# A hybrid SSM and attention encoder block on eight cores: five small rows and the positions loaded in the first stage

## What was changed

The five rows and the positions get their buffers outside stage_ssd, in the scope that also holds hT, and a semaphore that lives through both stages. SP issues their six loads in stage_norm, behind the last load of x and ahead of weight tile 4. stage_ssd takes the buffers from there, and its two waits for 96 stand where they stood, on the new semaphore.

```diff
@@ stage_norm, block.sync
             for p in range(4, TT):
                 load_x(p)
+            for small, at_row, width in keep["small_rows"].values():
+                sp.dma_start(small[:], ap["rows"][at_row:at_row + width].partition_broadcast(P)).then_inc(keep["small_in"], 16)
+            sp.dma_start(keep["positions"][:], ap["positions"]).then_inc(keep["small_in"], 16)
             for n in range(4, LAST + RAW):
                 w.load(sp, n)
@@ stage_ssd
-        dtb_row, alog_row = sb("dtb_row", [P, 2 * HEADS]), sb("alog_row", [P, 2 * HEADS])
-        a_exp = alog_row
-        kvn_row, qn_row, freq_row = sb("kvn_row", [P, KVR]), sb("qn_row", [P, QR]), sb("freq_row", [P, RH])
+        dtb_row, alog_row, freq_row, kvn_row, qn_row = (keep["small_rows"][n][0] for n in ("dtb", "alog", "freq", "kvn", "qn"))
+        a_exp, pos = alog_row, keep["positions"]
...
-        pos = sb("positions", [P, TT], I32)
...
-        rows_in, group_in, gate_in = sem("ssd_rows_in"), [sem(f"group_rows_in{s}") for s in range(2)], sem("gate_bias_in")
+        rows_in, group_in, gate_in = keep["small_in"], [sem(f"group_rows_in{s}") for s in range(2)], sem("gate_bias_in")
@@ stage_ssd, block.sync
-            sp.dma_start(dtb_row[:], ap["rows"][R_DTB:R_ALOG].partition_broadcast(P)).then_inc(rows_in, 16)
...
-            sp.dma_start(pos[:], ap["positions"]).then_inc(rows_in, 16)
@@ build
                 keep["hT"] = [sb(f"hT_{n}", [P, KT, HC], F32R, hidden) for n in ("hi", "lo")]
+                keep["small_rows"] = {n: (sb(f"{n}_row", [P, width], scope=hidden), at_row, width) for n, at_row, width in (
+                    ("dtb", R_DTB, 2 * HEADS), ("alog", R_ALOG, 2 * HEADS), ("freq", R_FREQ, RH), ("kvn", R_KVN, KVR), ("qn", R_QN, QR))}
+                keep["positions"], keep["small_in"] = sb("positions", [P, TT], I32, hidden), sem("small_rows_in")
```

## The computation

```python
h = rms_norm(x, norm_mix_pre)
proj = h @ w_in            # z | x,B,C | dt | q latent | kv latent | rope key | gates
# branch A: centred depthwise conv of 5 taps, SiLU, one chunked state-space scan
# per direction (8 groups, chunks of 128), D skip, gate SiLU(z), grouped norm
dt_f = softplus(dt_raw[..., :32] + dt_bias_fwd); a_f = -exp(a_log_fwd)
dt_b = softplus(dt_raw[..., 32:] + dt_bias_bwd); a_b = -exp(a_log_bwd)
y_ssm = y @ w_ssm_out
# branch B: latent attention, 16 heads
q = rms_norm(q_lat, q_a_norm) @ w_q_b; kv = rms_norm(kv_lat, kv_a_norm) @ w_kv_b
ang = positions[..., None] * inv_freq   # rotary angles
y_mla = attn @ w_mla_out
x = x + rms_norm((g_ssm * y_ssm + g_mla * y_mla) @ w_out, norm_mix_post)
x = x + rms_norm(square(relu(rms_norm(x, norm_mlp_pre) @ w_up)) @ w_down, norm_mlp_post)
```

## Baseline

| | us |
|---|---|
| median of 3 runs | 802.64 |
| lowest and highest run | 800.62 and 804.68 |
| the profiled execution | 806.82 |
| its span, slowest core (core 0) | 804.9 |
| its span, fastest core (core 5) | 790.6 |
| TensorE busy on core 0 | 740.5 (92%) |
| VectorE busy | 609.5 (76%) |
| ScalarE busy | 424.1 (53%) |
| GpSimd busy | 194.1 (24%) |

### Profiler output for the unedited kernel

One profiled execution on the slowest core, in us unless ns is written; L12 is line 12 of the kernel. 1 busy time (PEld: TensorE's weight loads), 2 busy tenths in 40 slices (PEclk: granted clock), 3 DMA queues, 4 the chain that ended last, 5 costly groups with the idle time before them and its releaser, 6 DMA issues. The chain is left out here.

```text
span 804.9 us, 10283 instructions; the slowest of 8 cores (790.6 to 804.9 us)
## 1 busy us (share of the span) xinstructions
PE 740.5 (92%) x3824; PEld 615.9 (77%) x3824; DVE 609.5 (76%) x781; ACT 424.1 (53%) x616; POOL 194.1 (24%) x271
## 2 busy tenths in 40 slices
PE   3999999999999999999999997997899997499996
PEld 3997788888888888888888766885677775278885
DVE  4643998788797777967878586787687776589996
ACT  5634255644434334344443555765576654378874
POOL 1000122507152171522716581200212210100000
PEclk9999999999999999999999998999999999799999
DMA  8725113121303212052131367449010008999993
GB/s 249 227 51 151 53 53 104 53 106 53 98 28 105 72 53 99 28 157 73 53 99 35 103 189 237 135 133 297 4 53 26 2 0 251 318 339 319 341 318 125
DMA packets 29585, 104.40 MB, mean 130 GB/s; under 512 B 3936, under 2 KB 4320, under 8 KB 29408
## 3 DMA queue, kind: packets, MB, share of 16 engines
q1 hardware_dynamic: 28512, 100.61, 40.0%
q0 software_dynamic: 1024, 3.15, 1.5%
HBM read 102.17 MB, written 1.57 MB: 129 GB/s over the span
## 5 line engine op out<-in xcount | busy, mean ns | idle before, releaser
L189 DVE TENSOR_TENSOR w_lo<-w_raw,w_hi 128x1024 fp32r<-128x1024 f32 x117 | 150.1, 1311 | 66.3 <-ACT w_hi L185 65.7
L199 PE MATMUL proj<-hT_hi,w_hi 128*128 128x512 f32 x384 | 154.9, 403 | 3.8 <-DVE w_lo L189 2.6
L185 ACT ACTIVATE w_hi<-w_raw 128x1024 fp32r<-128x1024 f32 x117 | 120.1, 1056 | 61.4 <-PE proj L201 33.3
L200 PE MATMUL proj<-hT_lo,w_hi 128*128 128x512 f32 x384 | 151.7, 395 | 0.0
L201 PE MATMUL proj<-hT_hi,w_lo 128*128 128x512 f32 x384 | 150.9, 393 | 0.0
L739 DVE SCALAR_TENSOR_TENSOR conv_sum<-conv_in,vec,conv_sum 128x1024 f32<-128x1024 f32 x96 | 129.4, 1348 | 3.4
L199 PEld LDWEIGHTS proj<-hT_hi,w_hi 128*128 128x128 f32 x384 | 72.2, 188 | 20.6 <-DVE w_lo L189 3.0
L201 PEld LDWEIGHTS proj<-hT_hi,w_lo 128*128 128x128 f32 x384 | 72.2, 188 | 16.6
L200 PEld LDWEIGHTS proj<-hT_lo,w_hi 128*128 128x128 f32 x384 | 72.3, 188 | 15.4
L524 POOL TENSOR_TENSOR conv_in<-conv_in,vec 128x14 f32<-128x14 f32 x48 | 12.3, 257 | 240.4 <-ACT conv_in L631 240.4
L682 ACT ACTIVATE conv_sum<-conv_sum 128x1024 f32<-128x1024 f32 x24 | 25.5, 1061 | 81.9 <-DVE conv_sum L739 81.9
(11 more groups left out here) (378 smaller groups left out, 1762.1 us busy)
## 6 DMA issues: line engine op xcount, KB each, us to landing
w_raw<-in_stream SPq DMA_DIRECT2D x123, 512.0 KB, 5.1
w_raw_more<-in_stream SPq DMA_DIRECT2D x50, 512.0 KB, 16.3
n_x<-in_x SPq DMA_DIRECT2D x8, 512.0 KB, 9.0
group_rows<-in_rows POOLq DMA_DIRECT2D x8, 256.0 KB, 4.3
scratch_y<-y_off POOLq DMA_DIRECT2D x8, 128.0 KB, 3.3
probs<-scratch_y SPq DMA_DIRECT2D x1, 1024.0 KB, 8.1
n_row<-in_rows SPq DMA_DIRECT2D x1, 512.0 KB, 7.5
gate_ssm<-in_rows SPq DMA_DIRECT2D x1, 512.0 KB, 7.0
```

What stands on the lines that cost most here:

```text
L185: self.nc.scalar.activation(self.hi_of(n)[:], self.raw_of(n)[:], ACT.Copy).then_inc(self.hi_done, 1)
L189: self.nc.vector.tensor_tensor(self.lo_of(n)[:], self.raw_of(n)[:], self.hi_of(n)[:].bitcast(F32), ALU.subtract).then_inc(self.lo_done, 1)
L199: pe.matmul(out, a[0], b[0], start=start, stop=False)
L200: pe.matmul(out, a[0], b[1], start=False, stop=False)
```

## Measured

Run time stayed within half a per cent, down by 0.4%.

| | before | changed |
|---|---|---|
| median of 20 runs | 802.65 | 799.77 |
| the profiled execution's slowest core, span | 804.9 | 797.3 |

The ratio of the changed kernel to the one before is 0.996, with a 95% interval of 0.9946 to 0.9974: 3.2 us less (2.1 to 4.3). Some executions here are slower by 2 to 10%, with a lower granted clock on some cores (0.85 on two of them where 865.84 us were timed), and all ratios leave these out. The two spans differ by more, 7.6 us, but each is of one execution, in which the cores end 14.3 us apart before and 11.5 in the changed kernel; the ratio is the measure.

What follows compares the result with a forecast made beforehand. TensorE was taken as the bound, stopped by VectorE and ScalarE waiting for six loads behind a barrier. Core 0's 1.98 + 1.18 + 0.03 = 3.2 us, from the median 802.64, gave 799.4 us, range 796.0 to 803.2.

Steps and rivals of the forecast that it cites:

- The chain from the loads to TensorE: State-space stage's start: six loads behind a barrier idle VectorE (10.89 us) and ScalarE, and 1.72 us reach TensorE.
- First wait: TensorE ahead of tile 8 on core 0: 1.72 us idle, to go whole, worth 1.98 us.
- second wait: TensorE ahead of tile 11 on core 0: 0.92 us idle, to go as well, worth 1.18 us.
- The overlap and the slow restart: Extra cost of each TensorE stop: 0.16 us of lost overlap between matmuls plus 0.10 for the later follower.
- Third wait: TensorE ahead of segments: 1.24 us idle, to stay at 1.21 behind ScalarE's copy of unit 0; 0.03 us booked.
- The other cores: Same stage: core 1 gains 2.3 us, core 4 gains 4.6, including 1.7 of work lost to its lower clock.
- The six loads in the first stage: Issued ahead of tiles 4 to 8, they make these 3.9 to 10.2 us later; no cost booked.
- the cover: First stage, 40 to 52 us: 12 us of quiet DMA engines before tile 4 is read, to hide the lateness.
- The fifth rival: First stage: the six loads take longer, tile 4 is late, TensorE stops about 8 us; 807.4 us, chance 0.02.
- The lead is used up at 137 us: VectorE's 9.5 us lead ends by its 2.56 us wait for POOL at 137.17; from there it follows TensorE.
- second case: Later waits such as the 0.84 at 231.76 also clear and a core keeps its clock; 796.9 us, chance 0.10.
- The third and fourth: Tail: third, earlier cores wait for the same bytes, 802.6 us, chance 0.12; fourth, crowding costs up to 6.6, 806.0, 0.06.

Runs made afterwards that it cites:

- The early turn: Changed kernel with TensorE turning unit 0 ahead of unit 2's product in slot 2; ratio to the kernel before 0.9949, the second time 0.9965.
- the runs with 18 and 48: Changed kernel with 18 or 48 more small loads, read by nothing, ahead of weight tile 4; ratios to the kernel before 1.0026 and 1.0488.

## Afterwards

### Why the prediction was right, and where it was off

- **The chain from the loads to TensorE** held, link by link. L754 was forecast within a microsecond of the barrier and idled 0.90 us; putting the loads back brought the waits back. Segments came at 99.24 us and not at the forecast 100.2, because this execution also reached the stage 1.07 us earlier; that is no part of the gain.
- **First wait**, 1.98 us for core 0, and **second wait**, 1.18: both gone, and with the third's 0.03 the sum of 3.19 stands against 44.42 - 41.27 = 3.15 measured on core 0. The overlap and the slow restart, 0.26 for each wait, were needed: the two idle times alone are 2.64.
- **Third wait**: forecast to stay at 1.21 with b_tok as its releaser, and it did. The early turn shows that the copy of that turn was its whole cause.
- **The other cores**: 2.3 for core 1 (measured 2.28) and 4.6 for core 4 (measured 4.20). The term that was off is the clock's 1.7 us: with 2.86 for the wait, 1.3 is left for it. The share of 0.21 was read as if TensorE had worked through the whole stretch at the lower level, but part of it was the wait itself: the clock on core 4 was at the lower level from about 75.5 us, and work began again at 75.87. Over all cores the gains are 2.2 to 4.2, with 3.0 in the mean.
- **The six loads in the first stage** cost nothing, as booked, and SP's six issues took 2.8 us and not 3.9. The lateness of 3.9 to 10.2 us was too large as well: on core 0 the DMA engines fell quiet near 40.5 us instead of 38.5, in an execution that runs 1.07 us earlier, so about 3 us of lateness. The Trainium skill's 2.0 us for one DMA (DMA: Bandwidth & Descriptors, Anatomy of one DMA) is stated for loads that GpSimd issues and is mostly the wait for the receipt of the last byte, so it gives no reason to lay six of them end to end. And the reading of the cover was wrong in kind. It took a quiet DMA share for room; a queue of small broadcasts is full at a share of 0.06. Behind six more loads the cover held, behind 18 more it did not. The fifth rival had its mechanism right (tile 4 late, TensorE idle ahead of it), and the ring order of the Trainium skill (DMA: Bandwidth & Descriptors, Queues, rings and completion order) is what the runs with 18 and 48 show: the tiles issued behind the small loads arrived behind them. The sum did not hang on it.
- **The lead is used up at 137 us**: the step named the wrong place for it. In the changed kernel VectorE waits 2.56 us for POOL at 130.40, 6.8 us earlier than at 137.17, though TensorE is 4.2 earlier (3.15, and 1.07 by the barrier); a wait for POOL is no proof that VectorE follows TensorE. From 164.32 us (168.63 before) VectorE is 4.3 earlier, as TensorE is. TensorE's next wait on core 0 came as forecast, 0.83 us at 227.47 against 0.84 at 231.76, with no new one between. That the gain passes on to the end of the stage is shown by the barrier: 438.1 to 435.2 us.
- **The rivals**: of the second case the later wait did not go, since that 0.84 stayed; a core that had lost its clock did keep it, which the sum for core 4 had already counted. The third and fourth, in the tail, ask for longer tails: they took 133.6 to 137.2 us after (135.8 in the mean) and 134.2 to 140.8 before (137.5). That is one execution of each, so it speaks against them without excluding a small part. The timed ratio leaves no room for them beyond its interval.

### What to carry to other kernels

A semaphore that counts several loads makes the first reader wait for the last of them; look who needs which, and whether the head of a stage stands behind a queue that the stage before has just filled. To cost the wait, walk from the idle engine to the one that bounds the time, and count the overlap and the restart behind each stop. For a place where loads are to hide, count the transfers ahead of the next needed one and how long each takes; the busy share of the DMA engines says little about small broadcasts.

### What was not expected of the hardware

- One load that spreads 64 bytes over 128 partitions occupied the queue for 1.17 us while the engines' share was 0.06, more than twice its issue time; with 512 bytes 18 such loads took SP 17.1 to 25.1 us to issue. Eight loads of 16-byte pieces behind the barrier put the next landings off by 9.8 us in the mean.
- In the run with the loads back behind the barrier, TensorE's granted clock fell after waits of 0.78 and 0.93 us (0.79 over 72 to 80 us), and after one of 1.65 us it did not. At the lower level matmuls start 0.43 us apart instead of 0.23. In the changed kernel, with neither wait, no core lost its clock in this stretch, and the stretch is equal on all cores.
